# The softmax's maximum and row sums moved from VectorE into eight ScalarE exponentials

## The chip, the cores and the metric

One Trainium2 chip, of which the kernel uses one core. The metric is the device time of one execution in microseconds (us).

## What is computed

Two layers; each is a feed-forward block, a mixer and a second feed-forward block, with RMS norms ahead of and behind each, on 512 positions of width 1024. The mixer runs a sliding-window attention (8 heads of 64, windows of two chunks of 64 keys, a learned sink per head) beside a gated linear recurrence (HGRN2). The change touches the attention's softmax alone:

```python
logits = jnp.where(valid, logits + bias, NEG_INF)
m = jnp.maximum(jnp.max(logits, axis=-1, keepdims=True), sink)
p = jnp.exp(logits - m)
probs = p / (jnp.sum(p, axis=-1, keepdims=True) + jnp.exp(sink - m))
o = jnp.einsum('bnhgqk,bnkhd->bnqhgd', probs, vw)
```

## The kernel before

All activations are held transposed, features on the 128 partitions and positions on the free axis. Each weight chunk of 128x1024 is read by a DMA, rounded to a high part by ScalarE (`split_hi`, L417) and its rest taken by GpSimd (`split_lo`, L360); TensorE multiplies three times, high by high, high by low and low by high (L676 to L678).

A mixer goes through four passes, t = 0 to 3. Each does one pair of attention heads and one pair of recurrent heads, and computes the projections of the next pair beside them. The engines run their own written-out instruction streams and meet at counting semaphores; nothing is reordered by a planner, so the order of the lines of an engine is its order in time.

The order on TensorE in a pass: the logits (L855, signals `qk_full`), for t > 0 a sum over squares (L720), a transpose of the recurrence's values (L865), `next_group(0)` (24 wide matmuls), `diagonal()` and `scores(0)` (L816, 64 small matmuls together), `next_group(1, 0, 4)` (12 wide ones), then a wait for `p_ready` and for `lv_used`, the transposes of the probabilities (L876, eight chunks), `scores(1)`, `next_group(1, 4, 7)`, the product with the values (L885), `scores(2)` and so on to `scores(6)`. `scores(l)` waits for `staged`, which `widen(l - 1)` of VectorE signals (L1163).

The order on VectorE: scale and bias the logits into `Slog` (L1127; `Slog` is 128 partitions by 8 query chunks by 128 keys, `Ssink` 8 columns behind it in the same tile `S`), the row maximum (L1133), its maximum with the sink (L1135), `Ssink` (L1137), the subtraction (L1138, signals `logit_ready`), `next_take(0)` (L973: TensorE's group 0 out of PSUM, for which it waits), and after `exp_ready` the row sum (L1144), the sink's share (L1146), the reciprocal (L1148) and the scaling (L1150, signals `p_ready`). Behind that come the copy of the diagonal scores (L1176, signals `lv_used`), `widen(0)` (L1162, L1163), `widen(1)` and the picks (L1173).

The order on ScalarE: a copy (L596), for t > 0 `head_norm` (L426, L428), the exponential of all of `S` in one instruction (L600, signals `exp_ready`), `ahead(0)` (a `split_hi`), the copies of the transposed probabilities (L604). GpSimd follows each `split_hi` with its `split_lo`, and adds a square once a pass (L394).

Of the kernel before, what the change touches and what calls it, by code (L numbers as in the profile page):

```python
# [27 lines left out]
ACT = mybir.ActivationFunctionType  # L28
# [3 lines left out]
AX_X = mybir.AxisListType.X  # L32

P = 128
DEPTH, SEQ, D_MODEL, D_FF = 2, 512, 1024, 2816
HEADS, HEAD_DIM, CHUNK = 8, 64, 64
WINDOW = 2 * CHUNK
# [119 lines left out]
def build_program(nc, xT, stream, params, sinks, rel_bias, one_hot, masks, out):  # L157
    with ExitStack() as ctx:
        def sb(name, shape, dt=F32, scope=ctx):
            return scope.enter_context(nc.sbuf_tensor(name, shape, dt))  # L160

        def sem(name):
            return ctx.enter_context(nc.semaphore(name))
# [18 lines left out]
        bias = sb("bias", [P, NT, WINDOW])  # L182
# [5 lines left out]
        small = sb("small", [P, 3, 8])  # L188
# [9 lines left out]
        S = sb("S", [P, 8 * WINDOW + 8])  # L198
# [12 lines left out]
        Slog = S[:, 0:8 * WINDOW].rearrange("p (n k) -> p n k", n=8)  # L211
        Ssink = S[:, 8 * WINDOW:]
# [46 lines left out]
        logit_ready = sem("logit_ready")  # L259
        exp_ready = sem("exp_ready")  # L260
# [147 lines left out]
        def _(act):  # L408
            def split_hi(L, c, i=0, per=0, cols=CW):

                n = c % RAW_SLOTS
                assert per % RAW_SLOTS == 0

                act.wait_ge(w_dma[n], (L * (LAYER_CHUNKS // RAW_SLOTS) + i * (per // RAW_SLOTS) + (c // RAW_SLOTS + 1)) * 16)

                act.wait_ge(w_used, L * LAYER_CHUNKS + i * per + (c + 1))
                act.activation(WHI[:, n, 0:cols], RAW[:, n, 0:cols], ACT.Copy).then_inc(w_hi, 1)  # L417
# [6 lines left out]
            def rsqrt_mean(dst, src, count):  # L424

                act.activation(dst, src, ACT.Ln, scale=1.0 / count, bias=eps[:, 0:1])  # L426
                act.drain()
                return act.activation(dst, dst, ACT.Exp, scale=-0.5)  # L428
# [122 lines left out]
            def mixer(L):  # L551
                pre(L, 1, C_KV, CW // 2)
                split_hi(L, C_KV + 5, cols=CW // 2)
                def gates(t):

                    act.preload_act_table_set("sigmoid_and_others")
                    act.wait_ge(proj_free, L * LAYER_JOBS + (J_GROUP0 + 4 * t + F + 1 + PROJ_BANKS))
                    act.activation(SIGF, PROJ[:, F, :], ACT.Sigmoid)
                    act.activation(SIGNF, PROJ[:, F, :], ACT.Sigmoid, scale=-1.0)
                    act.wait_ge(proj_free, L * LAYER_JOBS + (J_GROUP0 + 4 * t + Q + 1 + PROJ_BANKS))  # L560
                    act.activation(SIGQ, PROJ[:, Q, :], ACT.Sigmoid).then_inc(sig_ready, 1)
                    act.preload_act_table_set("natural_log_exp_and_others")

                def head_norm(t):

                    act.wait_ge(yh_sum, L * NT + (t + 1))
                    rsqrt_mean(YR[:, t, :], bank[7][:], HEAD_DIM).then_inc(yh_r, 1)
# [11 lines left out]
                def gate_out(n):  # L579

                    act.wait_ge(proj_free, L * LAYER_JOBS + (J_GROUPS + 4 * (NT - 1) + n + 1 + PROJ_BANKS))
                    act.activation(GATE[:, n, :], PROJ[:, n, :], ACT.Silu).then_inc(g_sig, 1)

                def z_high(k):

                    act.wait_ge(z_ready, L * KT + (k + 1))
                    act.activation(ZHI[:, k, :], Y[:, k, :], ACT.Copy).then_inc(z_hi, 1)

                for t in range(NT):
                    it = L * NT + t  # L590

                    def ahead(n):
                        split_hi(L, C_GROUPS + 4 * t + n + 2)

                    act.wait_ge(vtok_full, it + 1)
                    act.activation(VTOK[:].rearrange("p a b -> p (a b)"), bank[6][:], ACT.Copy).then_inc(vtok_ready, 1)  # L596
                    if t > 0:
                        head_norm(t - 1)
                    act.wait_ge(logit_ready, it + 1)
                    act.activation(S[:], S[:], ACT.Exp).then_inc(exp_ready, 1)  # L600
                    ahead(0)
                    for half in range(2):
                        act.wait_ge(pt_full, it * 2 + (half + 1))
                        act.activation(PT[:, 4 * half:4 * half + 4, :].rearrange("p a b -> p (a b)"),  # L604
                                       bank[4 + half][:], ACT.Copy).then_inc(pt_ready, 1)

                    act.wait_ge(pv_full, it + 1)
                    act.wait_ge(sq_free, L * LAYER_SQ + (Q_YA + t + 2))
                    act.activation(SQ[:, 0, :], bank[4][:], ACT.Square).then_inc(sq_done, 1)
                    act.activation(Y[:, t, :], bank[4][:], ACT.Copy).then_inc(ya_ready, 1)  # L610
                    ahead(1)
                    if t < NT - 1:
                        gates(t + 1)
                    else:
                        act.wait_ge(ya_sum, L + 1)
                        rsqrt_mean(RP[:], bank[3][:], ACT_WIDTH).then_inc(ya_r, 1)
                        act.preload_act_table_set("silu_and_others")
                    ahead(2)
                    if t == NT - 1:
                        for n in range(3):  # L620
                            gate_out(n)

                    act.wait_ge(lv_used, it * PICKS + PICKS)
                    act.wait_ge(lv_full, it * (NLEV + 1) + (NLEV + 1))
                    act.activation(SM[0:P // 2, :, P // 2:],
                                   pair[LEVEL_PAIR[NLEV - 1]][0:P // 2, :].rearrange("p (n u q) -> p n u q", n=2 * HCHUNKS, u=2)[:, :, 0, :],
                                   ACT.Copy).then_inc(top_used, 1)
                    act.wait_ge(kht_full, it + 1)
                    act.activation(KHT[:].rearrange("p a b -> p (a b)"), bank[4][:], ACT.Copy).then_inc(kht_ready, 1)
                    ahead(3)  # L630
                    if t == NT - 1:
                        split_hi(L, C_OUT + 2)
                        z_high(0)
                        z_high(1)

                    act.wait_ge(o_full, it + 1)
                    act.activation(Y[:, NT + t, :], bank[6][:], ACT.Copy)
                    act.activation(YSQ[:], bank[6][:], ACT.Square).then_inc(yh_sq, 1)
# [15 lines left out]
            for L in range(DEPTH):  # L654
                ffn(L, 0)
                mixer(L)
                ffn(L, 2)
# [306 lines left out]
        def _(dve):  # L964
            def take(L, c, dst, src, i=0, per=0, scale=True, four=None):


                if four is not None and four[1] < 3:
                    dve.wait_ge(four_full, L * 12 + four[0] * 3 + (four[1] + 1))
                else:  # L970
                    dve.wait_ge(w_used, L * LAYER_CHUNKS + i * per + (c + 1 + SPLIT_SLOTS))
                if scale:
                    return dve.tensor_tensor(dst, src, R[:], ALU.mult)  # L973
                return dve.tensor_copy(dst, src)  # L974
# [87 lines left out]
            def mixer(L):  # L1062
# [52 lines left out]
                for t in range(NT):  # L1115
                    it = L * NT + t
                    sink = par[:, L, P_SINK + t:P_SINK + t + 1]

                    def next_take(n):
                        take(L, C_GROUPS + 4 * t + n, PROJ[:, n, :], bank[n][:]).then_inc(proj_free, 1)  # L1120
# [4 lines left out]
                    for a, z, k0 in ((0, 1, CHUNK), (1, 4, 0), (4, 8, 0)):  # L1125
# [6 lines left out]
                    top = small[:, 0, :]  # L1132
                    dve.tensor_reduce(top, Slog, AX_X, ALU.max)  # L1133
                    dve.drain()
                    dve.tensor_scalar(top, top, sink, None, ALU.max)  # L1135
                    dve.drain()
                    dve.tensor_scalar(Ssink, top, sink, -1.0, ALU.subtract, ALU.mult)  # L1137
                    dve.tensor_tensor(Slog, Slog, top.unsqueeze(2).to_broadcast([P, 8, WINDOW]), ALU.subtract)\  # L1138
                        .then_inc(logit_ready, 1)
                    next_take(0)  # L1140

                    dve.wait_ge(exp_ready, it + 1)
                    row_total, inverse = small[:, 1, :], small[:, 2, :]
                    dve.tensor_reduce(row_total, Slog, AX_X, ALU.add)  # L1144
                    dve.drain()
                    dve.tensor_tensor(row_total, row_total, Ssink, ALU.add)  # L1146
                    dve.drain()
                    dve.reciprocal(inverse, row_total)  # L1148
                    dve.drain()
                    dve.tensor_tensor(Slog, Slog, inverse.unsqueeze(2).to_broadcast([P, 8, WINDOW]), ALU.mult)\  # L1150
                        .then_inc(p_ready, 1)

                    def widen(l):

# [70 lines left out]
            top = lbw[:, 4, :]  # L1225
# [25 lines left out]
            for L in range(DEPTH):  # L1251
                ffn(L, 0)
                mixer(L)
                ffn(L, 2)
# [114 lines left out]
```

## Time and profile before

| | |
|---|---|
| median of 3 runs | 1997.38 us (1996.94 to 1998.23) |
| the profiled execution | 1997.25 us, span from first to last instruction 1995.5 us |
| TensorE matmuls busy | 1940.2 us, 97% |
| GpSimd, VectorE, ScalarE busy | 871.6, 745.8 and 676.4 us |
| mean granted TensorE clock | 0.996 |

The profile names an instruction by engine, line and what it writes and reads: PE is TensorE's matmuls, PEld its weight loads, DVE is VectorE, ACT ScalarE, POOL GpSimd. A line can be that of a helper: L973 serves every projection, L417 and L360 every weight chunk. PSUM banks 4 to 7 are called `pair`. Times with two decimals are us from the start of the span. In a timeline the bracket at the end of a line is how long the engine was idle before it, and what ended that; "issue" means that no releaser was found. Instructions of an engine may overlap by their start-up, so the spacing of starts can be shorter than a duration.

### The profile page before, as it was taken

The numbers are of one execution on the slowest core, as the hardware profiler recorded it, in microseconds if no ns is written. First come the engines' busy times: TensorE is split into PE (matmuls) and PEld (weight loads), VectorE is DVE, ScalarE is ACT, GpSimd is POOL, SyncE is SP. The second block draws the span as 40 slices with busy tenths as digits, with TensorE's granted clock in tenths as the row PEclk, the third lists the DMA queues.
The fourth block names the chain that finished last, engine by engine and source line by source line (L and its number), as shares of the span: only waits on it lengthen the run. The fifth ranks groups of instructions, "written<-read, shape, count | busy, mean of one in ns | idle before, by whom it ended". The sixth has DMA issues, their size and how long they took to land.

```text
span 1995.5 us, 29211 instructions
## 1 busy us (share of the span) xinstructions
PE 1940.2 (97%) x11226; PEld 1586.8 (80%) x11226; DVE 745.8 (37%) x1126; ACT 676.4 (34%) x904; POOL 871.6 (44%) x407
## 2 busy tenths in 40 slices
PE   7999999999999999999999999999999999999998
PEld 5888888877777788888888888888777778888886
DVE  4222210377675422210162222005777663222103
ACT  4323232443444322332253232225333553323221
POOL 5444454442235534444464443545322354444452
PEclk9999999999999999999999999999999999999999
DMA  5332333221122223233222323332211223232331
GB/s 168 105 101 88 105 102 109 85 85 54 54 64 85 94 96 99 90 105 109 93 91 88 105 91 98 101 111 87 83 46 52 74 75 107 92 105 86 104 106 64
DMA packets 53208, 182.55 MB, mean 91 GB/s; under 512 B 6376, under 2 KB 9480, under 8 KB 53128
## 3 DMA queue, kind: packets, MB, share of 16 engines
q1 hardware_dynamic: 53128, 181.38, 28.0%
q8 instruction: 62, 1.02, 0.2%
q14 instruction: 18, 0.15, 0.0%
HBM read 178.87 MB, written 2.49 MB: 91 GB/s over the span
## 4 chain that ended last, share of the span: by engine, by line
PE 88%; DVE 6%; issue 2%; POOL 1%; DVEq 1%; POOLq 1%; ACT 1%; DMA 0%; SPq 0%; ACTq 0%
PE bank L676 25%; PE bank L678 24%; PE bank L677 24%; PE pair L816 2%; DVE SM L1173 2%; PE bank L694 2%; PE bank L695 1%; PE bank L702 1%; DVE HLO L1021 1%; PE pair L677 1%; PE pair L676 1%; PE pair L678 1%; POOL WLO L360 1%; POOLq L369 1%; DVE TREE_F L1161 1%
## 5 line engine op out<-in xcount | busy, mean ns | idle before, releaser
L360 POOL TENSOR_TENSOR WLO<-RAW,WHI 128x1024 fp32r<-128x1024 f32 (+1 forms) x336 | 795.2, 2386 | 1071.1 <-ACT WHI L417 1070.8
L677 PE MATMUL bank<-HLO,WHI 128*128 128x512 f32 x1616 | 629.8, 390 | 0.0
L676 PE MATMUL bank<-HHI,WHI 128*128 128x512 f32 x1568 | 620.8, 396 | 1.9 <-DVE TMP L973 1.0
L678 PE MATMUL bank<-HHI,WLO 128*128 128x512 f32 x1568 | 610.9, 390 | 0.0
L417 ACT ACTIVATE WHI<-RAW 128x1024 fp32r<-128x1024 f32 (+1 forms) x336 | 337.2, 1037 | 75.7 <-PE bank L678 57.7
L677 PEld LDWEIGHTS bank<-HLO,WHI 128*128 128x128 f32 x1616 | 303.5, 188 | 61.0 <-issue 0.5
L676 PEld LDWEIGHTS bank<-HHI,WHI 128*128 128x128 f32 x1568 | 294.2, 188 | 68.3 <-issue 3.2
L678 PEld LDWEIGHTS bank<-HHI,WLO 128*128 128x128 f32 x1568 | 294.3, 188 | 62.5
L676 PE MATMUL bank<-UHI,WHI 128*128 128x512 f32 x616 | 243.3, 395 | 0.0
L678 PE MATMUL bank<-UHI,WLO 128*128 128x512 f32 x616 | 243.3, 395 | 0.0
L677 PE MATMUL bank<-ULO,WHI 128*128 128x512 f32 x616 | 243.3, 395 | 0.0
L544 ACT ACTIVATE UHI<-UB 128x512 f32 (+1 forms) x88 | 55.7, 633 | 468.8 <-DVE UB L1052 468.8
L973 DVE TENSOR_TENSOR UB<-bank,R 128x512 f32<-128x512 f32 x88 | 60.8, 691 | 369.2 <-PE bank L678 369.2
L974 DVE COPY Y<-bank 128x512 f32<-128x512 f32 x42 | 29.0, 690 | 396.1 <-PE bank L678 378.9
L678 PEld LDWEIGHTS bank<-UHI,WLO 128*128 128x128 f32 x616 | 115.5, 187 | 28.3
L677 PEld LDWEIGHTS bank<-ULO,WHI 128*128 128x128 f32 x616 | 115.5, 187 | 28.3
L676 PEld LDWEIGHTS bank<-UHI,WHI 128*128 128x128 f32 x616 | 115.5, 187 | 28.2
L973 DVE TENSOR_TENSOR TMP<-bank,R 128x512 f32<-128x512 f32 x88 | 60.9, 692 | 181.8 <-PE bank L678 167.3
L500 ACT ACTIVATE SQ<-Y 128x512 f32<-128x512 f32 x42 | 26.6, 632 | 294.5 <-DVE Y L974 294.5
L539 ACT ACTIVATE TMP<-TMP 128x512 f32<-128x512 f32 x88 | 55.5, 631 | 150.0 <-DVE TMP L973 150.0
L694 PE MATMUL bank<-HHI,WHI 128*128 128x256 f32 (+1 forms) x272 | 88.5, 348 | 6.0 <-POOL WLO L360 5.9
L1056 DVE TENSOR_TENSOR ULO<-UB,UHI 128x512 f32 (+1 forms) x88 | 60.9, 692 | 81.4 <-ACT UHI L544 81.4
(183 smaller groups left out, 1854.0 us busy)
## 6 DMA issues: line engine op xcount, KB each, us to landing
RAW<-stream SPq DMA_DIRECT2D x336, 512.0 KB, 3.8
X<-xT SPq DMA_DIRECT2D x4, 512.0 KB, 7.6
yT<-X SPq DMA_DIRECT2D x16, 128.0 KB, 1.9
rel_scratch<-SM SPq DMA_DIRECT2D x1, 382.0 KB
mask_sb<-masks SPq DMA_DIRECT2D x1, 256.0 KB, 10.1
bias<-rel_scratch SPq DMA_DIRECT2D x2, 128.0 KB
par<-params SPq DMA_DIRECT2D x1, 60.0 KB, 2.3
par<-sinks SPq DMA_DIRECT2D x2, 2.0 KB, 3.5
```

Source lines behind the costliest of these rows:

```text
L360: pool.tensor_tensor(WLO[:, n, 0:cols], RAW[:, n, 0:cols], WHI[:, n, 0:cols], ALU.subtract)\
L417: act.activation(WHI[:, n, 0:cols], RAW[:, n, 0:cols], ACT.Copy).then_inc(w_hi, 1)
L539: act.activation(TMP[:], TMP[:], ACT.Silu).then_inc(silu_ready, 1)
L544: act.activation(u, UB[:], ACT.Copy).then_inc(u_hi, 1)
L676: pe.matmul(dst, WHI[:, slot, lhs], rhs_hi, start=first, stop=False)
L677: pe.matmul(dst, WHI[:, slot, lhs], rhs_lo, start=False, stop=False)
L678: ins = pe.matmul(dst, WLO[:, slot, lhs], rhs_hi, start=False, stop=last)
L694: pe.matmul(bank[j][:, w], WHI[:, slot, lhs], hi[:, k, w], start=start, stop=False)
L816: ins = pe.matmul(at(h, c, part), KE[rows, c * P + 64 * x:c * P + 64 * x + 64], moving(rows, c), start=True, stop=True)
L973: return dve.tensor_tensor(dst, src, R[:], ALU.mult)
L1056: dve.tensor_tensor(lo, UB[:], hi, ALU.subtract).then_inc(u_lo, 1)
L1173: return dve.copy_predicated(dst, mask.unsqueeze(1).to_broadcast([P, 2 * HCHUNKS, 64 // m, m]), src)
```

## The change

ScalarE no longer exponentiates all of `S` with one instruction. It issues eight for a pass, one per query chunk of 128 columns, each with the chunk's negated maximum as its per-partition bias and with the sum over its columns written out to `small[:, 1, n]`, and a ninth for the 8 columns of `Ssink`, which signals. VectorE gives the maximum its sign in the instruction that takes the sink into account, writes `Ssink` as sink minus maximum, and has no subtraction over `Slog` and no row sum. `next_take(0)` moves from before the wait for the exponentials to behind the scaling.

```diff
@@ ScalarE, mixer
                     act.wait_ge(logit_ready, it + 1)
-                    act.activation(S[:], S[:], ACT.Exp).then_inc(exp_ready, 1)
+                    for n in range(8):
+                        act.activation(Slog[:, n, :], Slog[:, n, :], ACT.Exp, bias=small[:, 0, n:n + 1],
+                                       accum_out=small[:, 1, n:n + 1])
+                    act.activation(Ssink, Ssink, ACT.Exp).then_inc(exp_ready, 1)
                     ahead(0)
@@ VectorE, mixer
                     dve.drain()
-                    dve.tensor_scalar(top, top, sink, None, ALU.max)
+                    dve.tensor_scalar(top, top, sink, -1.0, ALU.max, ALU.mult)
                     dve.drain()
-                    dve.tensor_scalar(Ssink, top, sink, -1.0, ALU.subtract, ALU.mult)
-                    dve.tensor_tensor(Slog, Slog, top.unsqueeze(2).to_broadcast([P, 8, WINDOW]), ALU.subtract)\
-                        .then_inc(logit_ready, 1)
-                    next_take(0)
+                    dve.tensor_scalar(Ssink, top, sink, None, ALU.add).then_inc(logit_ready, 1)
 
                     dve.wait_ge(exp_ready, it + 1)
                     row_total, inverse = small[:, 1, :], small[:, 2, :]
-                    dve.tensor_reduce(row_total, Slog, AX_X, ALU.add)
-                    dve.drain()
                     dve.tensor_tensor(row_total, row_total, Ssink, ALU.add)
                     dve.drain()
                     dve.reciprocal(inverse, row_total)
                     dve.drain()
                     dve.tensor_tensor(Slog, Slog, inverse.unsqueeze(2).to_broadcast([P, 8, WINDOW]), ALU.mult)\
                         .then_inc(p_ready, 1)
+                    next_take(0)
```

## Rows read from the trace of the kernel before

**Rows 1.** The page's busy time of each engine, with the number of instructions.
```profile
PE 1940.2 (97%) x11226; PEld 1586.8 (80%) x11226; DVE 745.8 (37%) x1126; ACT 676.4 (34%) x904; POOL 871.6 (44%) x407
```

**Rows 2.** Waits of TensorE's weight loads: us in total, times, longest.
```profile
PEld pair L876 <- issue: 8.8, 8, 1.7
```

**Rows 3.** Timeline of weight loads, t = 1, first layer: start, us, instruction, idle before.
```profile
473.87 0.86 PEld L876 LDWEIGHTS pair<-ident,S 128*128 128x128 f32 x8 [0.92 <-issue]
474.89 0.56 PEld L816 LDWEIGHTS pair<-QE,KE 64*64 64x64 f32 x32 [0.17 <-issue]
```

**Rows 4.** The same at t = 0, first layer.
```profile
434.24 0.86 PEld L876 LDWEIGHTS pair<-ident,S 128*128 128x128 f32 x8 [1.68 <-issue]
435.26 0.56 PEld L816 LDWEIGHTS pair<-QE,KE 64*64 64x64 f32 x32 [0.17 <-issue]
```

**Rows 5.** Weight loads elsewhere in t = 1: two switches from wide to small matmuls.
```profile
468.84 0.86 PEld L816 LDWEIGHTS pair<-PROJ,KE 64*64 64x64 f32 x32 [0.35 <-issue]
477.80 1.01 PEld L885 LDWEIGHTS pair<-PT,vwin 128*64 128x64 f32 x32 [0.36 <-issue]
```

**Rows 6.** Timeline of VectorE, t = 1, first layer.
```profile
464.98 0.23 DVE L1137 TENSOR_SCALAR S<-small,par 128x8 f32<-128x8 f32 x1
465.12 1.22 DVE L1138 TENSOR_TENSOR S<-S,small 128x1024 f32<-128x1024 f32 x1
468.95 0.69 DVE L973 TENSOR_TENSOR PROJ<-bank,R 128x512 f32<-128x512 f32 x1 [2.60 <-PE bank L678]
469.55 1.21 DVE L1144 TENSOR_REDUCE small<-S 128x8 f32<-128x1024 f32 x1
470.84 0.17 DVE L1146 TENSOR_TENSOR small<-small,S 128x8 f32<-128x8 f32 x1
...
471.36 1.23 DVE L1150 TENSOR_TENSOR S<-S,small 128x1024 f32<-128x1024 f32 x1
472.50 1.30 DVE L1176 COPY_PREDICATED SM<-mask_sb,pair 128x1024 f32<-128x1024 uint32 x1
473.69 0.41 DVE L1162 TENSOR_TENSOR KE<-KE,GATE 128x256 f32<-128x256 f32 x1
474.02 0.42 DVE L1163 TENSOR_TENSOR QE<-QE,GATE 128x256 f32<-128x256 f32 x1
```

**Rows 7.** Timeline of VectorE, t = 0, first layer.
```profile
425.48 0.23 DVE L1137 TENSOR_SCALAR S<-small,par 128x8 f32<-128x8 f32 x1
...
432.88 1.28 DVE L1176 COPY_PREDICATED SM<-mask_sb,pair 128x1024 f32<-128x1024 uint32 x1
```

**Rows 8.** Timeline of ScalarE, t = 1, first layer.
```profile
464.72 0.63 ACT L428 ACTIVATE YR<-YR 128x512 f32<-128x512 f32 x1
466.38 1.07 ACT L600 ACTIVATE S<-S 128x1032 f32<-128x1032 f32 x1 [1.03 <-DVE S L1138]
467.35 1.04 ACT L417 ACTIVATE WHI<-RAW 128x1024 fp32r<-128x1024 f32 x1
```

**Rows 9.** Groups of ScalarE by form: count, then us busy, mean ns of one.
```profile
L437 ACT ACTIVATE HHI<-X,par 128x512 fp32r<-128x512 f32 x28 | 19.6, 715 | 7.7 <-DVE X L1014 7.7
L437 ACT ACTIVATE HHI<-X,par 128x256 fp32r<-128x256 f32 x40 | 19.5, 499 | 8.7 <-DVE X L1014 8.7
...
L653 ACT ACTIVATE lbw<-lbw 128x8 f32<-128x8 f32 x1 | 0.2, 208 | 5.7 <-DVE lbw L1229 5.7
```

**Rows 10.** Timeline of GpSimd: t = 0, then t = 3 of the first layer.
```profile
443.81 1.30 POOL L394 TENSOR_TENSOR RP<-RP,SQ 128x512 f32<-128x512 f32 x1
...
562.75 1.57 POOL L394 TENSOR_TENSOR RP<-RP,SQ 128x512 f32<-128x512 f32 x1
```

**Rows 11.** Timeline of VectorE beside GpSimd's L394, t = 0 and t = 3.
```profile
443.83 1.56 DVE L1162 TENSOR_TENSOR KE<-KE,TREE_F 128x256 f32<-128x256 f32 x1
445.32 0.41 DVE L1163 TENSOR_TENSOR QE<-QE,TREE_F 128x256 f32<-128x256 f32 x1
...
562.76 0.41 DVE L1162 TENSOR_TENSOR KE<-KE,TREE_F 128x256 f32<-128x256 f32 x1
```

## The prediction

> **What bounds the kernel now.** Read the engines' busy time first: TensorE is busy 97% of the span and no other engine reaches half [rows 1]. So the end moves only by what TensorE's queue waits, and a cheaper VectorE or ScalarE is worth nothing by itself. The second view, the waits of its weight loads, tells where an idle stretch touches the softmax: ahead of the transposes of the probabilities (L876) lie 8.8 us in all 8 passes (2 layers, 4 head groups t) [rows 2]. Third, the timeline of weight loads divides it. The gap is 0.92 us at t = 1 [rows 3] and 1.68 us at t = 0 [rows 4]; six of 0.92 and two of 1.68 are 8.9, so the other passes are like these two. A switch from wide to small matmuls takes 0.35 or 0.36 with nobody to wait for [rows 5]. So 0.57 us is stall in each of the six passes with t > 0 and 1.33 in the two with t = 0: 6 x 0.57 + 2 x 1.33 = 6.1 us, 0.3% of the time. That is all this place can give.
>
> Who ends it? The name given is "issue", so go to VectorE's timeline. `L876` waits for `p_ready` (L1150) and for `lv_used` (L1176). L1150 is over at 471.36 + 1.23 = 472.59, before TensorE arrives; L1176 at 472.50 + 1.30 = 473.80, and the load starts at 473.87 [rows 3, 6]. At t = 0 it is 434.16 and 434.24 [rows 4, 7]. So the diagonal's copy, queued on VectorE behind the whole softmax, is what comes last. Behind it `widen(0)` (L1162, L1163) ends at 474.44, just ahead of `scores(1)` at 474.89: that is what is late next.
>
> **Removed.** The subtraction L1138 ran 1.22 us and the row sum L1144 1.21 us [rows 6]. The first ran between L1137 and the exponential, the second between `next_take(0)` and L1146. VectorE's wait in front of `next_take(0)`, 2.60 us for TensorE's group 0 [rows 6], falls away too, since the softmax no longer queues behind it; the step itself comes back behind L1150. The folded -1 and the reversed `Ssink` keep both tiny operations at their 0.23 us: nothing.
>
> **Added: the nine exponentials, C in all.** Before, one ACTIVATE of 1032 columns took 1.07 us [rows 8]. ACTIVATEs with a per-partition pointer (L437, as the new ones have) take 499 ns for 256 columns and 715 for 512 [rows 9], 0.84 ns a column, so 499 - 128 x 0.84 = 391 ns for 128. Neighbours on ScalarE overlap by 0.10 (466.38 + 1.07 against 467.35) [rows 8]. No row shows what writing the accumulated sum costs. Nearest is the smallest ACTIVATE, 8 columns, 208 ns [rows 9]. Lower bound: the sum is free and pairs overlap, 0.29 a head, C = 8 x 0.29 + 0.21 = 2.5 us. Upper bound: a separate step of 0.21 with no overlap at all, 0.60 a head, C = 5.0. I take 0.50 a head: a read of the sum can't overlap the ACTIVATE that makes it, but the next ACTIVATE can overlap the read. C = 8 x 0.50 + 0.21 = 4.2 us, against 1.07.
>
> **The new order at t > 0.** L1137 ends at 465.21; ScalarE is in L428 until 465.35 and can overlap by 0.10, so the first exponential starts at 465.25 [rows 6, 8], and `exp_ready` comes at T = 465.25 + C = 469.45. On VectorE, with the spacings of starts in [rows 6] and 0.04 from engine to engine: L1146 at T + 0.04, L1150 at T + 0.56, `next_take(0)` at T + 1.70, L1176 from T + 2.30 to T + 3.60, L1162 at T + 3.49 if nothing blocks it. TensorE unhindered would start the transposes at 473.87 - 0.57 = 473.30, and L1176 with 0.07 of signal is there at T + 3.67 = 473.12. `next_take(0)` finds its group done (468.95 before) and nobody needs its bank before the next pass.
>
> Behind the exponentials in ScalarE's queue waits `ahead(0)`, the split of a weight chunk (L417), and behind that GpSimd's L360. Before, L417 started at 467.35 [rows 8]; now at T - 0.10 = 469.35, 2.0 us later, and its chunk is used only in `next_group(2, ...)`, behind `scores(2)`, so no weight comes late. But GpSimd now runs beside other work of VectorE. The rows show that the two exclude each other: L1162, 0.41 us otherwise [rows 6], took 1.56 beside GpSimd's L394, and L1163 behind it ended at 445.73, 0.62 after L394; and L394 took 1.57 instead of 1.30 beside an L1162 [rows 10, 11]. In the new order L1150 starts first (T + 0.56), GpSimd, due at T + 1.02, gets in at T + 1.79 and ends at T + 4.17, and L1162 is held till then: L1163 ends at T + 4.79 and `scores(1)` starts at T + 4.83 = 470.08 + C at the earliest. TensorE wants it at 473.30 + 1.02 = 474.32 and had it at 474.89. So a pass gains the full 0.57 up to C = 4.24, nothing at C = 4.81, and loses beyond.
>
> The Trainium skill (SBUF — State Buffer, on the shared port pair) has this as a rule: a VectorE operation with two SBUF inputs and a GpSimd operation that reads SBUF lock each other out for a whole instruction, and the first to start wins. The trace agrees with the 1.56 us above. What the rows show only once is GpSimd held by VectorE. Were it not held behind L1150, it would end at T + 3.40, L1162 would not wait, and the sum below would be 4.7 us instead of 4.4.
>
> **At t = 0** ScalarE is idle, so the start is 425.71 + 0.04 = 425.75, and `scores(1)` can start at 425.75 + C + 4.83 = 430.58 + C. TensorE wants it at 434.24 - 1.33 + 1.02 = 433.93 and had it at 435.26: full gain of 1.33 up to C = 3.35, nothing at 4.68. With C = 4.2 it gains 0.48.
>
> **Sum.** 6 x 0.57 + 2 x 0.48 = 4.4 us. Everything behind `scores(1)` in a pass (widening, picks, the value product, the later splits) hangs on TensorE and shifts as a whole. The profiled execution took 1997.25 us, a span of 1995.5 and 1.75 around it, and the median of the runs is 1997.38, practically the same. 1997.3 - 4.4 = 1992.9 us. Ends: C = 2.5 gives 6.1, 1991.2; C = 5.0 gives 6 x (-0.19) + 2 x (-0.32) = -1.8, 1999.1.
>
> **Rivals.** First, the stall is exchanged: ScalarE's longer chain takes the place of VectorE's. With 0.57 a head, that is little overlap, C = 4.8, `scores(1)` starts where it did, and the time is 1997.3. For it speaks that 3.1 us more on ScalarE stand against 2.4 us taken from VectorE and a wait on TensorE. Second, on the other side: the sum's read waits for the ACTIVATE's end, the next ACTIVATE waits for the read, and the read costs more than the smallest ACTIVATE, say 0.31. Then 0.70 a head, C = 5.8, each pass with t > 0 loses 0.99 and each with t = 0 1.12: 8.2 us, 2005.5. It decides from C = 5.3 (0.63 a head) on. Against it: every neighbouring pair on ScalarE overlaps, and the bound of 0.60 already has none. Third, the change doesn't reach the end since the gain is eaten by a later wait in the pass, as that of `scores(2)` for the picks: no change, 1997; against it, that wait is counted from `scores(1)` and moves with it.
>
> **How the numbers follow.** About 0.2%, 4 us, is what a measurement of this kernel can tell from no change. The forecast passes that mark only for C below 4.3. Chances: 0.46 that C is below it (forecast), 0.40 for the exchanged stall, with the eaten gain in it, 0.14 for slower. The range holds both bounds of C and a little of the second rival: 1990.8 to 2001.0.
>
> **What would show it.** In the profile after: eight ACTIVATEs of 128 columns a pass, and the distance of the first to the last as C; the gap before L876 at 0.35 in all passes with t > 0; L1150 no more behind `next_take(0)`; L360 stretched beyond 2.4 us beside L1150 and L1162 above 0.41. Wrong it is if C lies beyond 4.8, if the gap before the transposes closes and `scores(1)` then waits by as much, or if GpSimd's work meets a later step of VectorE that is on the path.

## The result, and the profile after

The changed kernel takes 1989.63 us (median of 6 runs, 1989.43 to 1989.80) against 1997.18 beside it: 7.6 us less, ratio 0.9962 with a 95% interval of 0.9951 to 0.9973. The forecast was 1992.9 and the range ended at 1990.8, so the change is faster, as forecast, and by more than the working allowed for at all: it had 6.1 us as all that this place can give. The profiled execution took 1989.48 us, its span 1987.7 against 1995.5.

Lines behind the softmax have shifted: L816, L876, L1150, L1162, L1163, L1173 and L1176 of before are L819, L879, L1148, L1161, L1162, L1172 and L1175 now, and L973 is L976. The page's busy times:

```profile
PE 1937.3 (97%) x11226; PEld 1586.8 (80%) x11226; DVE 729.2 (37%) x1110; ACT 693.7 (35%) x1032; POOL 876.6 (44%) x407
```

VectorE has lost 16.6 us, ScalarE gained 17.3, as against [rows 1], and neither is what counts. That stands in TensorE's waits (us in total, times, longest), where [rows 2] had 8.8 us:

```profile
PEld pair L879 <- issue: 0.3, 2, 0.2
```

Its timeline of weight loads, first t = 0, then t = 1 (start, us, instruction, idle before), beside [rows 3 to 5]:

```profile
428.25 0.86 PEld L819 LDWEIGHTS pair<-PROJ,KE 64*64 64x64 f32 x32 [0.35 <-issue]
432.54 0.89 PEld L879 LDWEIGHTS pair<-ident,S 128*128 128x128 f32 x8 [0.17 <-issue]
433.60 0.56 PEld L819 LDWEIGHTS pair<-QE,KE 64*64 64x64 f32 x32 [0.17 <-DVE QE L1162]
...
467.15 0.86 PEld L819 LDWEIGHTS pair<-PROJ,KE 64*64 64x64 f32 x32 [0.35 <-issue]
471.08 0.19 PEld L681 LDWEIGHTS bank<-HHI,WLO 128*128 128x128 f32 x1
471.31 1.02 PEld L879 LDWEIGHTS pair<-ident,S 128*128 128x128 f32 x8
472.50 0.57 PEld L819 LDWEIGHTS pair<-QE,KE 64*64 64x64 f32 x32 [0.17 <-issue]
```

At t = 1 the transposes follow the last wide load by 471.31 - 471.08 - 0.19 = 0.04 us, where 0.92 lay before, and their own loads are spread a little more, so that `scores(1)` follows 1.19 after their start and not 1.02. From the loads of `diagonal()` to those of `scores(1)` it is 472.50 - 467.15 = 5.35 us instead of 474.89 - 468.84 = 6.05 [rows 3, 5]: 0.70 to 0.71 gained. At t = 0 the gap falls from 1.68 to 0.17, and `scores(1)` follows by 1.06 instead of 1.02: 1.47 gained. 6 x 0.71 + 2 x 1.47 = 7.2 us of the 7.6; the rest is within what runs of one kernel differ by.

ScalarE at t = 1, where [rows 8] had one instruction. A head is now an exponential (ACTIVATE) and a read of its accumulated sum. Shown are the first pair, the starts of the second and the eighth, the ninth exponential and the weight split.

```profile
463.57 0.40 ACT L601 ACTIVATE S<-S,small 128x128 f32<-128x128 f32 x1
463.87 0.19 ACT L601 ACTIVATION_READ_ACCUMULATOR S<-S,small 128x1 f32 x1
463.96 0.38 ACT L601 ACTIVATE S<-S,small 128x128 f32<-128x128 f32 x1
...
466.27 0.39 ACT L601 ACTIVATE S<-S,small 128x128 f32<-128x128 f32 x1
466.66 0.19 ACT L603 ACTIVATE S<-S 128x8 f32<-128x8 f32 x1
466.76 1.04 ACT L417 ACTIVATE WHI<-RAW 128x1024 fp32r<-128x1024 f32 x1
```

Eight heads take 466.66 - 463.57 = 3.09 us, so a head costs 0.386 (0.39 + 0.19, with 0.10 of overlap on both sides), and C is 466.66 + 0.19 - 463.57 = 3.28 us. VectorE and GpSimd in the same pass, as in [rows 6]:

```profile
463.29 0.23 DVE L1140 TENSOR_SCALAR S<-small,par 128x8 f32<-128x8 f32 x1
466.88 0.17 DVE L1144 TENSOR_TENSOR small<-small,S 128x8 f32<-128x8 f32 x1 [3.36 <-ACT S L603]
...
467.40 1.23 DVE L1148 TENSOR_TENSOR S<-S,small 128x1024 f32<-128x1024 f32 x1
468.55 0.68 DVE L976 TENSOR_TENSOR PROJ<-bank,R 128x512 f32<-128x512 f32 x1
469.15 1.32 DVE L1175 COPY_PREDICATED SM<-mask_sb,pair 128x1024 f32<-128x1024 uint32 x1
470.36 0.83 DVE L1161 TENSOR_TENSOR KE<-KE,GATE 128x256 f32<-128x256 f32 x1
471.11 0.41 DVE L1162 TENSOR_TENSOR QE<-QE,GATE 128x256 f32<-128x256 f32 x1
```
```profile
467.88 3.03 POOL L360 TENSOR_TENSOR WLO<-RAW,WHI 128x1024 fp32r<-128x1024 f32 x1 [10.62 <-ACT WHI L417]
```

The copy L1175 is over at 470.47, 0.8 us before TensorE comes for it. GpSimd's L360 started at 467.88, inside L1148, and took 3.03 us instead of 2.40, so it was held until that ended; L1161, started at 470.36, took 0.83 instead of 0.41 and ended 0.28 behind L360's end at 470.91.

### The profile page after: what moved, and what is told of

Read it like the earlier page. It is cut to its first block, busy times and chain, and to the rows that moved or that the text cites. A ratio compares the mean times of both kernels' runs of the same rounds, so it can differ in the third digit from the quotient of the medians.

```text
span 1987.7 us, 29315 instructions
## 1 busy us (share of the span) xinstructions
PE 1937.3 (97%) x11226; PEld 1586.8 (80%) x11226; DVE 729.2 (37%) x1110; ACT 693.7 (35%) x1032; POOL 876.6 (44%) x407
## 3 DMA queue, kind: packets, MB, share of 16 engines
q8 instruction: 62, 1.02, 0.2%
## 4 chain that ended last, share of the span: by engine, by line
PE 88%; DVE 6%; issue 2%; POOL 1%; POOLq 1%; DVEq 1%; ACT 1%; DMA 0%; SPq 0%; ACTq 0%
PE bank L679 25%; PE bank L681 25%; PE bank L680 25%; PE pair L819 2%; DVE SM L1172 2%; PE bank L697 2%; PE bank L698 1%; PE bank L705 1%; DVE HLO L1024 1%; PE pair L680 1%; PE pair L679 1%; PE pair L681 1%; POOL WLO L360 1%; POOLq L369 1%; DVE TREE_F L1160 1%
## 5 line engine op out<-in xcount | busy, mean ns | idle before, releaser
L360 POOL TENSOR_TENSOR WLO<-RAW,WHI 128x1024 fp32r<-128x1024 f32 (+1 forms) x336 | 799.9, 2400 | 1058.3 <-ACT WHI L417 1057.9
L976 DVE TENSOR_TENSOR UB<-bank,R 128x512 f32<-128x512 f32 x88 | 60.8, 691 | 369.3 <-PE bank L681 369.3
L976 DVE TENSOR_TENSOR TMP<-bank,R 128x512 f32<-128x512 f32 x88 | 60.9, 692 | 181.7 <-PE bank L681 167.5
```

Source lines behind the costliest of these rows:

```text
L360: pool.tensor_tensor(WLO[:, n, 0:cols], RAW[:, n, 0:cols], WHI[:, n, 0:cols], ALU.subtract)\
```

## The experiments

Each starts from the changed kernel unless it says otherwise. Changes are counted from the changed kernel's 1989.63 or from the kernel before beside them (1997.0 to 1997.2).

**1. The exponentials without the move.**

```diff
                     dve.tensor_scalar(Ssink, top, sink, None, ALU.add).then_inc(logit_ready, 1)
+                    next_take(0)
...
                         .then_inc(p_ready, 1)
-                    next_take(0)
```

> The changed kernel with next_take(0) back ahead of the wait for the exponentials. Theory (VectorE and GpSimd lock each other out, so the move pays by keeping the scaling ahead of GpSimd's L360): in the passes with t > 0 next_take(0) must wait for TensorE's group 0, ends at about the time when L360 starts, and the sink's sum or the scaling behind it is held for L360's 2.4 us; the transposes come 1.4 to 2.0 us late in six passes, 8.7 to 12 us in all: 1998 to 2002 us. At t = 0 nothing is lost. Rival (2.4 us taken from VectorE are the whole gain, the move is worth nothing): the copy L1175 is done before TensorE arrives and the time is that of the change, 1989.6.

1996.96 us, a little below the 1998 to 2002 expected; ratio to the kernel before 0.9999 (0.9989 to 1.0008). All of the gain is gone. VectorE and GpSimd at t = 1:

```profile
467.96 0.16 DVE L1145 TENSOR_TENSOR small<-small,S 128x8 f32<-128x8 f32 x1
468.47 3.00 DVE L1149 TENSOR_TENSOR S<-S,small 128x1024 f32<-128x1024 f32 x1
471.38 1.28 DVE L1175 COPY_PREDICATED SM<-mask_sb,pair 128x1024 f32<-128x1024 uint32 x1
```
```profile
467.97 2.40 POOL L360 TENSOR_TENSOR WLO<-RAW,WHI 128x1024 fp32r<-128x1024 f32 x1 [10.62 <-ACT WHI L417]
```

L1145 slipped in 0.01 us ahead of L360; the scaling L1149 came behind it and ends at 471.47, 1.10 after L360, so that it took 3.00 us instead of 1.23. The gap before the transposes is 1.38 us in these passes, `scores(1)` comes 6.52 after `diagonal()` instead of 5.35: 6 x 1.17 = 7.0 us, and 7.3 were measured. The theory's 1.4 to 2.0 a pass was too high. At t = 0 nothing is lost: the gap before the transposes is not there in either layer.

**2. The move without the exponentials** (from the kernel before).

```diff
                         .then_inc(logit_ready, 1)
-                    next_take(0)
...
                         .then_inc(p_ready, 1)
+                    next_take(0)
```

> The kernel before with the move of next_take(0) alone. Theory (lock): the row sum ends at 0.3 us after L360 has started, so the sink's sum is held until L360 ends, the scaling is no earlier than before, and next_take(0) now stands between it and the diagonal's copy: 0.6 us later in all eight passes, 4.8 us: 2002.0. Rival (no lock, the wait for group 0 was what cost): the copy ends 1.4 us earlier, the stall is gone: 1990.0.

2002.33 us (2000.21 to 2004.00), ratio 1.0027 (1.0016 to 1.0037): slower than before by 5.3 us, in the direction that the lock has it. The row sum L1143 ends at 469.34, 0.2 us after L360 has started:

```profile
468.12 1.22 DVE L1143 TENSOR_REDUCE small<-S 128x8 f32<-128x1024 f32 x1 [1.13 <-ACT S L600]
469.42 2.09 DVE L1145 TENSOR_TENSOR small<-small,S 128x8 f32<-128x8 f32 x1
```
```profile
469.12 2.37 POOL L360 TENSOR_TENSOR WLO<-RAW,WHI 128x1024 fp32r<-128x1024 f32 x1 [9.53 <-ACT WHI L417]
```

An addition of 8 columns takes 2.09 us: it ends at 471.51, and L360 at 471.49. The gap before the transposes grows by 0.44 in six passes and by 0.57 in two, 3.8 us in all, where 0.6 in all eight were expected; that the median met the 2002.0 so closely is in part luck. The profiled execution was the fastest, 3.2 us above the kernel before; where the other runs lost 0.7 to 3.8 us more isn't shown.

The kernel before has the same hold on its path, at t = 0 (VectorE, then GpSimd):

```profile
430.45 0.94 DVE L1146 TENSOR_TENSOR small<-small,S 128x8 f32<-128x8 f32 x1
```
```profile
428.96 2.40 POOL L360 TENSOR_TENSOR WLO<-RAW,WHI 128x1024 fp32r<-128x1024 f32 x1 [9.54 <-ACT WHI L417]
```

The sink's sum is held there for 0.77 us, until L360 ends at 431.36. At t = 1 it starts at 470.84 [rows 6], when L360 is just over, since `next_take(0)` has kept it waiting that long. So one part alone brings nothing, the other alone costs 5.3 us, and both together bring 7.6.

**3. The bias without the accumulated sums.**

```diff
-                        act.activation(Slog[:, n, :], Slog[:, n, :], ACT.Exp, bias=small[:, 0, n:n + 1],
-                                       accum_out=small[:, 1, n:n + 1])
+                        act.activation(Slog[:, n, :], Slog[:, n, :], ACT.Exp, bias=small[:, 0, n:n + 1])
...
                     row_total, inverse = small[:, 1, :], small[:, 2, :]
+                    dve.tensor_reduce(row_total, Slog, AX_X, ALU.add)
+                    dve.drain()
```

> The changed kernel without the accumulated sums: eight exponentials with the bias, and the row sum back on VectorE behind them. The price of the sums' reads: C falls from 3.28 to 2.5 us, 0.10 a head. Theory (lock): L360 starts before the sink's sum, which is held until it ends; the copy is 1.7 us late in six passes and 2.6 us in two: about 2005 us. Rival (no lock, the shorter ScalarE chain makes up for the row sum): 1989.6.

2006.65 us, ratio 1.0046 (1.0029 to 1.0063), 17.0 us slower than the change, though ScalarE's chain is shorter:

```profile
467.61 2.44 ACT L601 ACTIVATE S<-S,small 128x128 f32<-128x128 f32 x8
469.96 0.19 ACT L602 ACTIVATE S<-S 128x8 f32<-128x8 f32 x1
```

C is 469.96 + 0.19 - 467.61 = 2.54, so the eight reads of the accumulator cost 0.74, 0.09 each. VectorE's row sum and sink's sum, then GpSimd:

```profile
470.19 1.22 DVE L1143 TENSOR_REDUCE small<-S 128x8 f32<-128x1024 f32 x1 [2.62 <-ACT S L602]
471.48 2.10 DVE L1145 TENSOR_TENSOR small<-small,S 128x8 f32<-128x8 f32 x1
```
```profile
471.18 2.37 POOL L360 TENSOR_TENSOR WLO<-RAW,WHI 128x1024 fp32r<-128x1024 f32 x1 [9.89 <-ACT WHI L417]
```

The row sum and L360 both hang on the end of the exponentials, so a shorter chain doesn't change their order: behind 470.15, L360 starts after 1.03 us and the sink's sum, with the row sum ahead of it, after 1.33. It takes 2.10 us, until L360 ends. The gap before the transposes is 1.72 at t = 1.

**4. What is there to gain at most.**

```diff
-                    for n in range(8):
-                        act.activation(Slog[:, n, :], Slog[:, n, :], ACT.Exp, bias=small[:, 0, n:n + 1],
-                                       accum_out=small[:, 1, n:n + 1])
-                    act.activation(Ssink, Ssink, ACT.Exp).then_inc(exp_ready, 1)
+                    act.activation(S[:], S[:], ACT.Exp).then_inc(exp_ready, 1)
...
-                    dve.tensor_tensor(row_total, row_total, Ssink, ALU.add)
+                    dve.tensor_tensor(row_total, top, Ssink, ALU.add)
```

> The changed kernel with one exponential over all of the tile and no subtraction of the maximum and no row sum anywhere (left out: the logits aren't shifted, and the maximum stands in for the sum). What is there to gain at this place at most. Theory (the change has used all of the stall): no difference to the change, 1989.6, though ScalarE's chain is 2.2 us shorter. Rival (some stall is left, as t = 0's wait of 0.17 for the widening): 1987 to 1989.

This kernel leaves out the subtraction of the maximum and the row sum. 1989.92 us, ratio to before 0.9964 (0.9950 to 0.9978): the change's time, with ScalarE's chain 2.2 us shorter. `scores(1)` follows `diagonal()` by 5.34 to 5.35 us in all eight passes. The change has taken all that this wait held, and that was 7.2 to 7.6 us, not 6.1.

**5 and 6. A longer chain on ScalarE.** Two copies ahead of the ninth exponential; the second kernel has them twice, with a drain between.

```diff
+                    act.activation(UB[:].rearrange("p (a n) -> p a n", a=4), ones[:].unsqueeze(1).to_broadcast([P, 4, P]), ACT.Copy)
+                    act.activation(TMP[:].rearrange("p (a n) -> p a n", a=4), ones[:].unsqueeze(1).to_broadcast([P, 4, P]), ACT.Copy)
                     act.activation(Ssink, Ssink, ACT.Exp).then_inc(exp_ready, 1)
```

> The changed kernel with two copies of 512 columns into unused tiles ahead of the ninth exponential: the chain on ScalarE is about 1.07 us longer, C = 4.35, near the 4.2 that the prediction took. By the rows after the change the copy and the widening have 0.94 us of slack in the passes with t > 0 and 0.05 with t = 0: 6 x 0.13 + 2 x 1.02 = 2.8 us lost, 1992.4. By the prediction's own formula for this C (0.46 and 0.33 gained): 1993.9. Rival (GpSimd's L360, later by as much, meets a later step): slower than 1995.

> The same with four such copies and a drain, about 2.3 us longer, C = 5.6, where the prediction had its slower rival (C = 5.8, 2005.5). By the slack after the change: 6 x 1.36 + 2 x 2.25 = 12.7 us lost, 2002.3. By the prediction's formula for this C: 6 x 0.79 + 2 x 0.92 = 6.6 us slower than before, 2003.8.

1992.06 us (ratio 0.9976, 0.9966 to 0.9985) and 2004.30 us (ratio 1.0037, 1.0022 to 1.0051). With two copies C is 4.33, 1.05 us more. The distance from `diagonal()` to `scores(1)` grows by 0.12 in the passes with t > 0 and by 0.98 in those with t = 0, 2.7 us in all against 2.4 measured (the profiled execution was the slowest of nine, 1994.07). Against the kernel before that is 0.58 and 0.49 gained a pass, where the prediction's formulas give 0.48 and 0.35 for this C. So from C on the working held to 0.14 us a pass, and C was a term that was mis-sized. With four copies C is 5.55 and the kernel is slower than before by 7.1 us, where the formulas give 6.2. The slower rival was thus about right in its price; its deciding point, 5.3, lies between the two kernels and wasn't tried, and the changed kernel's C of 3.28 is far below it. The traces account for 12.2 of the 14.7 us lost behind the change (6 x 1.31 + 2 x 2.19); for the rest see the last section.

**7. The first way to use the lock: a later L360 put elsewhere.** Behind the change `scores(5)` still waits 1.55 to 1.60 us in six passes. VectorE in the changed kernel at t = 1, where GpSimd's third L360 ran from 484.07 to 486.46:

```profile
484.41 2.08 DVE L1160 TENSOR_TENSOR TREE_F<-TREE_F 128x16 f32<-128x16 f32 x1
```

```diff
                     if t < NT - 1:
+                        ahead(2)
                         gates(t + 1)
...
                         act.preload_act_table_set("silu_and_others")
-                    ahead(2)
+                        ahead(2)
```

> The changed kernel with ahead(2) moved ahead of gates(t + 1) on ScalarE in the passes with t < 3, so that GpSimd's third L360 of a pass runs right behind L394 instead of beside widen(3). Theory (lock): TREE_F's product L1160, held for 2.0 us by that L360, is held 0.6 us at most, and scores(4)'s wait of 1.60 (0.36 with nobody to wait for) goes: six passes, up to 1.24 us each, 7.4 us: 1982.2. Rival (no lock, or the gates now come late for VectorE's inputs): no gain, 1989.6 or more.

(The wait of 1.60 us that this and the next expectation give to `scores(4)` is that of `scores(5)`, which `widen(4)` releases, and the one of 0.53 to 0.60 is that of `scores(4)`.)

1993.82 us, and single runs from 1985.83 to 2002.58; ratio to before 0.9986 (0.9973 to 0.9999). One trace has both outcomes. Where GpSimd's L394 is the one that is held (1.58 us instead of 1.30), L1162 takes its 0.41, the third L360 does no harm and `scores(5)` waits 0.36. Where L394 is not held, L1162 waits for it and L1163 for the L360 right behind it. First layer's t = 1 and second layer's t = 0 on VectorE:

```profile
479.98 0.41 DVE L1162 TENSOR_TENSOR KE<-KE,TREE_F 128x256 f32<-128x256 f32 x1
480.31 1.51 DVE L1163 TENSOR_TENSOR QE<-QE,TREE_F 128x256 f32<-128x256 f32 x1
...
1420.33 1.56 DVE L1162 TENSOR_TENSOR KE<-KE,TREE_F 128x256 f32<-128x256 f32 x1
1421.81 2.56 DVE L1163 TENSOR_TENSOR QE<-QE,TREE_F 128x256 f32<-128x256 f32 x1
```

GpSimd in the same two places:

```profile
479.96 1.58 POOL L394 TENSOR_TENSOR RP<-RP,SQ 128x512 f32<-128x512 f32 x1
481.50 2.57 POOL L360 TENSOR_TENSOR WLO<-RAW,WHI 128x1024 fp32r<-128x1024 f32 x1
...
1420.31 1.30 POOL L394 TENSOR_TENSOR RP<-RP,SQ 128x512 f32<-128x512 f32 x1
1421.56 2.53 POOL L360 TENSOR_TENSOR WLO<-RAW,WHI 128x1024 fp32r<-128x1024 f32 x1
```

In both places L394 is recorded 0.02 us ahead of L1162, so the starts don't tell who got in first; only the durations do. In the second, TensorE stands still for 2.74 us before `scores(4)`, and the next loads are slow for some 3 us:

```profile
1424.49 0.97 PEld L820 LDWEIGHTS pair<-QE,KE 64*64 64x64 f32 x32 [2.74 <-issue]
...
1426.18 0.33 PEld L682 LDWEIGHTS bank<-HHI,WLO 128*128 128x128 f32 x1
```

The same wait of 2.74 stands in the second layer's t = 2, and in the four other passes with t < 3 L394 gives way and takes 1.58. The 1982.2 expected was missed: the theory was right on the lock and wrong in counting on an order that is settled by hundredths of a microsecond. That the other runs differ by how many passes fall which way fits their spread, but they have no trace.

**8. The second way: the second L360 put beside the picks.**

```diff
                                        bank[4 + half][:], ACT.Copy).then_inc(pt_ready, 1)
+                    ahead(1)
                     act.wait_ge(pv_full, it + 1)
...
                     act.activation(Y[:, t, :], bank[4][:], ACT.Copy).then_inc(ya_ready, 1)
-                    ahead(1)
```

> The changed kernel with ahead(1) moved from behind ScalarE's two copies of the attention's output to behind the copies of the transposed probabilities, so that GpSimd's second L360 runs beside the picks (copies that it didn't stretch in any trace so far) and the square's sum L394 beside widen(2), and the third L360 comes 1.0 us earlier. Theory (lock, the order of the two engines decides): scores(4)'s wait of 1.60 falls to about 0.5 and scores(3)'s of 0.53 to 0.60 to 0.36 in six passes: 7 to 8 us, about 1982; and as no L360 is due within 0.3 us of a widening's start, the times of single runs stay within 1 us, where those of e7_split_early spread from 1985.8 to 2002.6. Rival (L394 or an L360 catches the first instruction of a widening): spread as wide as in e7_split_early.

1984.14 us (1983.84 to 1985.03), ratio to before 0.9935 (0.9922 to 0.9949), 5.5 us faster than the change and faster than both kernels. GpSimd at t = 1, then VectorE's picks and the product that was held before:

```profile
473.76 2.39 POOL L360 TENSOR_TENSOR WLO<-RAW,WHI 128x1024 fp32r<-128x1024 f32 x1 [3.37 <-ACT WHI L417]
482.60 2.38 POOL L360 TENSOR_TENSOR WLO<-RAW,WHI 128x1024 fp32r<-128x1024 f32 x1 [4.57 <-ACT WHI L417]
```
```profile
473.80 2.71 DVE L1172 COPY_PREDICATED SM<-mask_sb,pair 128x512 f32<-128x512 uint32 x2
...
483.17 1.84 DVE L1160 TENSOR_TENSOR TREE_F<-TREE_F 128x16 f32<-128x16 f32 x1 [0.45 <-PE pair L819]
```

The picks run beside an L360 in 2.71 us, 2.69 alone. `scores(5)` waits 0.77 to 0.87 instead of 1.55 to 1.60 and `scores(4)` 0.36 instead of 0.53 to 0.60: some 1.0 us in six passes. The third L360 still catches L1160, so the 0.5 expected for the wait of 1.60 and the 1982 weren't reached. The runs lie within 1.2 us.

**9. The stall without the softmax change** (from the kernel before): the move, and GpSimd's L360 taken away from the softmax.

```diff
-                    ahead(0)
                     for half in range(2):
                         act.wait_ge(pt_full, it * 2 + (half + 1))
...
                                        bank[4 + half][:], ACT.Copy).then_inc(pt_ready, 1)
+                    ahead(0)
```

> The kernel before, with next_take(0) moved and with ahead(0), whose chunk GpSimd's L360 takes, moved behind the copies of the transposed probabilities: the subtraction, the row sum and the one exponential stay. Theory (what kept the copy L1176 late was L360 running beside the sink's sum): without L360 there the sink's sum starts right behind the row sum, the copy ends 1.4 us earlier, the whole stall goes: 1997.1 - 7.2 = 1989.9, though VectorE keeps its 2.4 us of work. Rival (the work taken from VectorE is what counts): no faster than before, or as the move alone, 2002.

1990.21 us, ratio 0.9966 (0.9953 to 0.9980). VectorE, GpSimd and TensorE's loads at t = 1:

```profile
467.36 0.17 DVE L1145 TENSOR_TENSOR small<-small,S 128x8 f32<-128x8 f32 x1
...
469.62 1.31 DVE L1176 COPY_PREDICATED SM<-mask_sb,pair 128x1024 f32<-128x1024 uint32 x1
```
```profile
474.56 2.39 POOL L360 TENSOR_TENSOR WLO<-RAW,WHI 128x1024 fp32r<-128x1024 f32 x1 [17.03 <-ACT WHI L417]
```
```profile
471.58 1.02 PEld L876 LDWEIGHTS pair<-ident,S 128*128 128x128 f32 x8
```

The sink's sum takes 0.17 us again, and the copy is over at 470.93, 0.65 before TensorE comes. With the subtraction, the row sum and the single exponential all in place, 7.0 us of the change's 7.6 are there. This tells most: against experiment 2 only the place of one weight split differs, and 12.1 us lie between them. L360's new place without the move of `next_take(0)` wasn't tried, so what it is worth alone isn't shown. In the kernel before the sink's sum isn't held at t = 1, where it is late by the wait for group 0, and is held for 0.77 us at t = 0.

## Why the prediction was wrong in size and right in sign

- What bounds the kernel, and who ends the wait (the diagonal's copy, queued behind the softmax): right. The wait is gone and the pass is shorter by as much; experiment 4 shows that nothing of it is left.
- "A switch from wide to small matmuls takes 0.35 or 0.36 with nobody to wait for": this step failed. It was read from switches to tiles of 64x64 and 128x64 [rows 5]. The transposes load 128x128 tiles; with nobody to wait for they follow after 0.04 us, and `scores(1)` comes 0.17 later in return (experiment 4 has this in all eight passes). So the stall was 0.71 and 1.47 us, not 0.57 and 1.33: 8 x 0.14 = 1.1 us more, and "all this place can give" was 7.2, not 6.1. This is what carried the time below the range.
- "A read of the sum can't overlap the ACTIVATE that makes it", 0.50 us a head: this failed too. The read does exist as an instruction of its own and takes 0.19, near the 0.21 of the smallest ACTIVATE, but it overlaps on both sides. A head is 0.386, C 3.28 instead of 4.2. With C = 3.28 the prediction's own formulas give 6 x 0.57 + 2 x 1.33 = 6.1 instead of 4.4. Both terms together make the 2.8 us from 4.4 to 7.2. Both bounds of C held, but the range took its low end from the first term as if that were certain.
- The removed 1.22 and 1.21 us, the order on VectorE and its spacings: right to 0.1 us. With `exp_ready` at 466.85, L1148 started 0.55 and L1175 ended 3.62 after it, where 0.56 and 3.60 stood.
- The lock of VectorE and GpSimd: right. L360 held behind the scaling ended at T + 4.06 (4.17 stood there), and the widening at T + 4.67 (4.79). The rule quoted from the Trainium skill (SBUF — State Buffer, on the shared port pair) agrees with the runs in both directions: 3.03 us for a held L360 and 2.09 for a held addition of 8 columns. But the prediction used it only for what came behind the copy. It didn't ask what the lock did to the two parts of the change apart, and so put `next_take(0)`'s move down as a wait that "falls away". For t > 0 that wait goes only if L360 doesn't take its place. Experiments 1, 2 and 9 show that in this kernel the change pays through the order of VectorE's two-input operations against one L360: with all of VectorE's work kept, 7.0 of the 7.6 us are there.
- The exchanged stall and the slower rival: neither came about. At C = 4.33 (experiment 5) the kernel is still 5.1 us faster than before, at 5.55 (experiment 6) it is slower. The eaten gain: no, `scores(2)`'s wait of 0.65 moved along unchanged.

## What to carry to other kernels

When two engines exclude each other as VectorE and GpSimd do here, look beyond an edit's instructions to the order in which it leaves them: work taken away brought nothing in experiment 1, and an order changed brought 7.0 us in experiment 9. List, for each VectorE operation with two SBUF inputs on the path, which GpSimd operation may be running when it starts, and move the GpSimd work beside operations that it doesn't touch (here the predicated copies, 2.71 us beside it and 2.69 alone, and L976's moves out of PSUM, 0.68 to 0.69 either way). Keep an edge of some tenths of a microsecond, since the order settled by 0.02 us in experiment 7 came out differently from pass to pass. And take the cost of a switch with nobody to wait for from the same shapes of tiles.

## What the runs showed that was not expected

- An accumulated sum on ScalarE is a second instruction of 0.19 us that overlaps by 0.10 with its neighbours on both sides: 0.09 us a head net (experiment 3).
- An operation of 8 columns can take 2.09 us. Its own length says nothing on what a held start costs.
- After the wait of 2.74 us in experiment 7 the weight loads took 0.33 us instead of 0.19 until about 1427.8, and the mean granted clock of that stretch was 0.91 of full speed, where the stretch before had 1.00:

```profile
1400.00:1420.00 20.00, 19.49 (x267) 15.57 (x264) 12.59 (x24) 10.04 (x26) 5.07 (x2) 1.00 0.09 30
1420.00:1440.00 20.00, 17.65 (x188) 13.66 (x190) 15.07 (x26) 6.14 (x10) 6.48 (x4) 0.91 0.22 68
```

(columns: stretch, its length, busy time of PE, PEld, DVE, ACT and POOL, granted clock, DMA share, GB/s.) Between 1424 and 1428 the clock was 0.57 to 0.58, near the lower of its two levels (1.2 and 2.4 GHz). So a long wait of TensorE can cost more than itself. It doesn't always: behind the same wait of 2.74 at 1503.49 in the same trace the clock stayed at 1.00.
- Experiments 3 and 6, with gaps up to 2.63 and 2.40 us, lost 3.1 and 2.5 us beyond what the distance from `diagonal()` to `scores(1)` accounts for. Behind the gap of 2.61 the loads of `scores(1)` took 0.94 us instead of 0.56:

```profile
435.07 0.86 PEld L878 LDWEIGHTS pair<-ident,S 128*128 128x128 f32 x8 [2.61 <-issue]
436.09 0.94 PEld L818 LDWEIGHTS pair<-QE,KE 64*64 64x64 f32 x32 [0.17 <-issue]
```

The clock was 0.57 from 436 to 440 there, and again behind the gap of 2.63 in the second layer. In each of these two passes `scores(2)` came 0.9 to 1.0 us later than the gap accounts for. Then `scores(4)` waited 1.14 and 1.17 us instead of 0.60, since an L360 held the first product of `widen(3)` (L1161) to 0.99 and 1.01 us instead of 0.42. Together that is 3.0 of the 3.1 us. In experiment 6 the second layer's gap of 2.40 was followed by a clock of 0.61 and by the same two losses, 1.5 us. The first layer's gap of 2.40 was followed by a clock of 1.00 and neither of them. The remaining 1.0 of its 2.5 us isn't settled.
